# A stage of expert layers: a smaller read-back ring and two earlier steps in its table rounds

## The chip, the cores and the metric

The program runs on one core of a Trainium2 chip, in one launch. The time is device microseconds of that core. Five engines run side by side, each in its own order: PE (TensorE, matrix products), DVE (VectorE), ACT (ScalarE), POOL (GpSimd, here only starting gathers) and SP (SyncE, here only starting transfers). They wait for each other through semaphores.

## The reference, cut to what matters

The reference runs two blocks of layers. The change touches one stage: PEER of the first block's first layer, 8 product-key heads over 16,384 single-neuron experts, for 512 tokens.

```python
q = (hb @ wq).reshape(tc, PEER_HEADS, 2, PEER_HALF)
s = jnp.einsum('thpk,hpnk->thpn', q, keys)
s_top, i_top = lax.top_k(s, PEER_TOPK)
cand = s_top[:, :, 0, :, None] + s_top[:, :, 1, None, :]
best, pos = lax.top_k(cand.reshape(tc, PEER_HEADS, -1), PEER_TOPK)
g = jax.nn.softmax(best.astype(jnp.float32), -1).astype(hb.dtype)
act = jax.nn.gelu(jnp.einsum('td,thed->the', hb, u[eid]), approximate=False)
return jnp.einsum('the,thed->td', g * act, v[eid])
```

## The kernel before, in words

The stage is `first_experts`. Three of its four token tiles (384 tokens) are worked densely: every expert's product is computed and weighted by a table that is zero where the expert was not picked. The fourth tile gathers its 128 picks a token. Each engine's instructions are written by a class (`ExpertsVector`, `ExpertsTensor`, `ExpertsScalar`, `ExpertsSync`, `ExpertsPool`), as one list in program order. There is no scheduler: an engine works its list in that order, and a wait at one instruction holds all behind it. The 128 blocks of 128 experts are worked in rounds, first 128 up rounds, then 128 down rounds.

An **up round** r of each engine:

- PE (`products_u`): 24 matmuls of block r into a PSUM bank (high part of the weights by high and low hidden states, low part by the high ones). Then, where a table group belongs to the round, `table_of`: eight matmuls, four tokens' tables of expert weights.
- ACT: `gelu(r)` empties the bank, `split_high(r + 3)` rounds the block three ahead to its high part, `shares` scales the first key's one-hot rows of the four tokens of a group by their weights ("hot rows", L3297, tile `hot_weighted`), `table_out` copies a finished group out of PSUM.
- DVE: `split_low(r + 3)` subtracts the high part (L2925), `equal` makes the one-hot rows of one group (L3058, tile `equal`), and then come *pieces*: parts of the top-16 selection at first, later multiply-adds of the gathered tile. A budget of nanoseconds fixes at build time which pieces stand in which round.

The 96 groups belong to rounds 32 to 115: one a round, two in the twelve even rounds 60 to 82. `equal` has two buffers and `hot_weighted` two.

The waits between them: `gelu(r)` and `split_high(r + 3)` wait for the products of block r; `split_low(r + 3)` for `split_high(r + 3)`; the products of block r + 3 for `split_low(r + 3)`. `shares(g)` waits for `equal(g)`; `table_of(g)` for `shares(g)` and for an emptied bank; `equal(g)` for the table of group g - 2, whose buffer it takes.

A **down round** r: PE adds one block's weighted activations times its output vectors (18 matmuls in halves of 512 columns). DVE's list is `split_weights(r + 2)`, `weigh(r + 3)` (activations times table), `split_low` of the block three ahead, pieces. ACT's is the block's high part, then the high part of the weighted activations. The activations of 108 blocks don't stay on chip: they were written to DRAM in the up rounds and are read back by SP into the ring `ge_in`, beside the tables (`load_w`, 1536 KB every eight rounds) and the blocks (`load_unit`, 1024 KB every two rounds). SP starts these at the end of even rounds, one after another, on one queue.

Of the kernel before, what the change touches and what calls it, by code (L numbers as in the profile page):

```python
# [16 lines left out]
P = 128  # L17
# [2753 lines left out]
def peer(nc, G, layer, col, tiles, mod=None, mixed=None):  # L2771
# [81 lines left out]
PAUSE_FROM = 120  # L2853
STAY, RING, GE_SLOTS = 20, 4, 5
GROW_AT = 40
QUERY_ROUNDS = range(120, 124)

E_SIGNALS = (
    "high_done low_done scored gelu_done ge_stored_0 ge_stored_1 ge_landed_0 ge_landed_1 ge_landed_2 ge_landed_3 ge_landed_4 score_ready score_v score_s "
    "h_turned h_kept sel_step shift_ready exp_ready sel_ready sel_turned table_ready eq_ready hot_ready w_ready w_out "  # L2860
# [5 lines left out]
class Experts:  # L2866


    def __init__(self, G, S, B, mod, turn_no):
        self.G, self.S, self.B, self.mod, self.turn_no = G, S, B, mod, turn_no  # L2870
        self.ge_stored = (S.ge_stored_0, S.ge_stored_1)
        self.ge_landed = (S.ge_landed_0, S.ge_landed_1, S.ge_landed_2, S.ge_landed_3, S.ge_landed_4)
        self.w_stored, self.w_landed = (S.w_stored_0, S.w_stored_1), (S.w_landed_0, S.w_landed_1)
        self.mod_landed = (S.mod_landed_0, S.mod_landed_1)
        self.at = B.at
# [20 lines left out]
    def tables_in(self, r):  # L2896

        return [g for g in range(TABLES) if TABLE_ROUND[g] == r]

    def equals_in(self, r):  # L2900

        return [g for g in range(TABLES) if r == (TABLE_ROUND[g - 2] if g >= 2 else TABLES_AT - 1)]

# [15 lines left out]
class ExpertsVector(Experts):  # L2919
# [158 lines left out]
    def weigh(self, dve, r):  # L3078
        S, B = self.S, self.B
        n, j = self.weights_of(r)  # L3080
        m = (r - STAY) // 2
        if r < STAY:
            dve.wait_ge(S.gelu_done, self.expert(r) + 1)
        elif r % 2 == 0:
            dve.wait_ge(self.ge_landed[m % GE_SLOTS], 16 * (m // GE_SLOTS + 1))
        if j == 0:
            dve.wait_ge(self.w_landed[n % 2], 16 * (n // 2 + 1))
        if r >= 1:
            dve.wait_ge(S.aw_split, r)
        ge = self.gelu_at(self.expert(r)) if r < STAY else B.ge_in[:, m % GE_SLOTS, r % 2, :]  # L3090
        w = B.w_in[:, n % 2, :, j * BLOCK:(j + 1) * BLOCK]
        dve.tensor_tensor(B.aw[:, :].rearrange("p (b t) -> p b t", t=BLOCK), ge.rearrange("p (b t) -> p b t", t=BLOCK), w,
                          ALU.mult).then_inc(S.aw_done, 1)
# [11 lines left out]
    def run(self, dve):  # L3105
# [11 lines left out]
        for r in range(N_KEYS):  # L3117
            at["now"] = r
            if r < N_KEYS - 1:
                self.split_low(dve, r + LEAD)  # L3120
            for g in self.equals_in(r):
                self.equal(dve, g)
            left += self.up_budget(r)
            while left > 0:
                left -= next(pieces, left)
# [145 lines left out]
class ExpertsScalar(Experts):  # L3271
# [53 lines left out]
    def run(self, act):  # L3325
# [12 lines left out]
        for r in range(N_KEYS):  # L3338
            if r == N_KEYS - 1:
                self.high_weights(act, 0)  # L3340
                self.high_weights(act, 1)
            self.gelu(act, r)
            if r in (0, 2):
                keep_rows(r // 2)
            self.split_high(act, r + LEAD)
            for g in self.tables_in(r + 1):
                self.shares(act, g)
            for k in range(len(TILES)):
                if r == at[f"shift{k}"]:
                    act.wait_ge(S.shift_ready, k + 1)  # L3350
                    act.activation(B.ex[:, :, :], B.shift[:, :, :], ACT.Exp).then_inc(S.exp_ready, 1)
            u = self.mod_unit(r)
            if u is not None:
                mod.part_out(act, u, S.parts_ready, S.parts_out, S.sums_ready)
                if u == mod.hi - 1:
                    mod.out(act, S.sums_ready, S.mod_out)
            for g in self.tables_in(r - 1):
                self.table_out(act, g)
            self.gates(act, r)
# [21 lines left out]
class ExpertsSync(Experts):  # L3381
# [7 lines left out]
    def load_ge(self, sp, m):  # L3389
        B = self.B  # L3390
        if m >= GE_SLOTS:
            sp.wait_ge(self.S.aw_done, STAY + 2 * (m - GE_SLOTS + 1))
        sp.dma_start(B.ge_in[:, m % GE_SLOTS, :, :], B.ge_dram[:, 2 * m:2 * m + 2, :]).then_inc(self.ge_landed[m % GE_SLOTS], 16)

# [9 lines left out]
    def run(self, sp):  # L3404
# [5 lines left out]
        for p in range(UNITS_U):  # L3410
# [14 lines left out]
            if p == UNITS_U - 2:  # L3425
                assert stored == BLOCKS
                sp.wait_ge(S.table_ready, DT)
                for b in range(2):
                    sp.wait_ge(self.ge_stored[b], 16 * (N_KEYS - STAY) // (2 * UJ))
                for m in range(GE_SLOTS):  # L3430
                    self.load_ge(sp, m)
                for b in range(2):
# [3 lines left out]
        for q in range(UNITS_U):  # L3436
            r = UJ * (q + 1)
            sp.wait_ge(S.pv_done, r)
            if UNITS_U + q + E_SLOTS < 2 * UNITS_U:
                self.load_unit(sp, UNITS_U + q + E_SLOTS)  # L3440
            if GE_SLOTS <= (r - STAY) // 2 + GE_SLOTS < (N_KEYS - STAY) // 2:
                self.load_ge(sp, (r - STAY) // 2 + GE_SLOTS)
            n = (r - KEPT) // 8 + 2
# [50 lines left out]
def first_experts(nc, G, mixed, mod):  # L3494
# [31 lines left out]
    B.v_rows = room(65, 16).take("chosen_v", [P, V_SLOTS, D], F32)  # L3526
    B.ge_in = room(81, 15).take("gelu_in", [P, GE_SLOTS, 2, DW], F32)
    B.stage = room(16, 16).take("pair_weights_out", [P, 2, N_KEYS, BLOCK], F32)
# [2740 lines left out]
```

## Time and profile before

| | us |
|---|---|
| median of 3 runs | 3691.3 |
| lowest and highest | 3688.0, 3693.93 |
| the profiled execution's own time | 3688.0 |
| its span, first to last instruction | 3686.2 |

| engine | busy us | share of the span |
|---|---|---|
| PE | 3516.4 | 95% |
| DVE | 2731.1 | 74% |
| ACT | 1690.3 | 46% |
| POOL | 348.6 | 9% |

The shares are averages over the whole program. The stage of the change is about a third of it, from 474 us to 1703 us of the span by the first and last split of a block. The profile page's slices show PE at 9 or 8 tenths in that time, and DMA at 5 to 9 tenths.

### The profile page before, as it was taken

Reading aid. Unit: us, or ns where it says so; the run is one execution under the profiler, and the core shown is the slowest. Engines: PE = TensorE matmul, PEld = TensorE weight load, DVE = VectorE, ACT = ScalarE, POOL = GpSimd, SP = SyncE. Lnnn points to the kernel's source line nnn. Section 1 sums busy time; section 2 is a strip of 40 time slices with the busy share of each in tenths; the row PEclk is TensorE's granted clock in tenths of the full one; section 3 lists DMA queues with packets and bytes.
Section 4 is the critical chain, followed back from the end, with each engine's and each line's share of the span. In section 5 each row is a group of like instructions: output and inputs, shape, how many; then the busy total and the mean of one; then the engine's idle time right before and its main releaser. Section 6 shows DMA issues by size and latency. Waiting matters only on the chain. (4 is left out here: it accounts for less than half of the span.)

```text
span 3686.2 us, 56123 instructions
## 1 busy us (share of the span) xinstructions
PE 3516.4 (95%) x21807; PEld 3143.1 (85%) x21807; DVE 2731.1 (74%) x5467; ACT 1690.3 (46%) x3033; POOL 348.6 (9%) x274
## 2 busy tenths in 40 slices
PE   7999999989999999998999999999997899989899
PEld 6777998989998888887778999988886889988798
DVE  4557379988885888887546987778887677767775
ACT  4343333556663333334543444443334545564554
POOL 0000000014443333330000000000000000000000
PEclk9999999999999999999999999999998999999999
DMA  5133357569998999995124765556664214432143
GB/s 229 71 115 137 138 194 300 173 224 340 371 375 296 333 391 370 377 357 186 56 86 156 233 220 172 169 197 243 242 245 165 98 63 169 186 142 109 69 183 137
DMA packets 184072, 766.75 MB, mean 208 GB/s; under 512 B 23360, under 2 KB 70976, under 8 KB 133888
## 3 DMA queue, kind: packets, MB, share of 16 engines
q1 hardware_dynamic: 146944, 628.92, 47.3%
q0 software_dynamic: 36864, 134.23, 9.4%
q8 instruction: 175, 2.87, 0.3%
q14 instruction: 89, 0.73, 0.1%
HBM read 696.24 MB, written 66.85 MB: 207 GB/s over the span
## 5 line engine op out<-in xcount | busy, mean ns | idle before, releaser
L2925 DVE TENSOR_TENSOR expert_ring_low<-expert_ring,expert_high 128x1024 fp32r<-128x1024 f32 x256 | 312.9, 1222 | 143.5 <-ACT expert_high L3283 137.2
L3283 ACT ACTIVATE expert_high<-expert_ring 128x1024 fp32r<-128x1024 f32 x256 | 270.6, 1057 | 276.2 <-PE ps L3217 264.0
L2192 ACT ACTIVATE expert_high<-expert_ring 128x1024 fp32r<-128x1024 f32 x256 | 270.6, 1057 | 211.3 <-PE ps L2119 211.3
L1922 DVE TENSOR_TENSOR expert_ring_low<-expert_ring,expert_high 128x1024 fp32r<-128x1024 f32 x256 | 311.6, 1219 | 70.7 <-ACT expert_high L2192 70.7
L3178 PE MATMUL ps<-hidden_high,expert_high 128*128 128x384 f32 x1024 | 352.6, 344 | 0.0
L3179 PE MATMUL ps<-hidden_low,expert_high 128*128 128x384 f32 x1024 | 344.4, 336 | 0.0
L3180 PE MATMUL ps<-hidden_high,expert_ring_low 128*128 128x384 f32 x1024 | 344.0, 336 | 0.0
L2088 PE MATMUL ps<-peer_hT_high_peer,expert_high 128*128 128x256 f32 x1024 | 293.9, 287 | 0.6 <-DVE expert_ring_low L1922 0.5
L2089 PE MATMUL ps<-peer_hT_low,expert_high 128*128 128x256 f32 x1024 | 287.0, 280 | 0.0
L2090 PE MATMUL ps<-peer_hT_high_peer,expert_ring_low 128*128 128x256 f32 x1024 | 287.0, 280 | 0.0
L3484 POOL DMA_INDIRECT x<-in_peer_rows,spots x128 | 171.1, 1336 | 971.0 <-ACT mod_next L2378 558.8
L3217 PE MATMUL ps<-expert_high,weighted_high 128*128 128x512 f32 x768 | 237.7, 391 | 9.4 <-DVE weighted_low L3098 9.4
L3217 PE MATMUL ps<-expert_ring_low,weighted_high 128*128 128x512 f32 x768 | 237.0, 390 | 0.0
L3217 PE MATMUL ps<-expert_high,weighted_low 128*128 128x512 f32 x768 | 237.0, 390 | 0.0
L5596 PE MATMUL ps<-hT_high,units_high 128*128 128x256 f32 x704 | 200.2, 284 | 0.0
L5596 PE MATMUL ps<-hT_low,units_high 128*128 128x256 f32 x704 | 199.5, 283 | 0.0
L5596 PE MATMUL ps<-hT_high,weight_ring_low 128*128 128x256 f32 x704 | 199.4, 283 | 0.0
L3490 POOL DMA_INDIRECT chosen_v<-in_peer_v,spots x128 | 171.1, 1336 | 263.2 <-DVE x L3048 246.9
L2088 PEld LDWEIGHTS ps<-peer_hT_high_peer,expert_high 128*128 128x128 f32 x1024 | 194.4, 190 | 1.2 <-DVE expert_ring_low L1922 1.2
L219 DVE TENSOR_TENSOR weight_ring_low<-weight_ring,units_high 128x1024 fp32r<-128x1024 f32 (+1 forms) x148 | 166.9, 1189 | 38.3 <-ACT units_high L210 38.1
L3178 PEld LDWEIGHTS ps<-hidden_high,expert_high 128*128 128x128 f32 x1024 | 194.1, 190 | 0.8 <-issue 0.8
L2089 PEld LDWEIGHTS ps<-peer_hT_low,expert_high 128*128 128x128 f32 x1024 | 194.7, 190 | 0.0
(790 smaller groups left out, 9616.4 us busy)
## 6 DMA issues: line engine op xcount, KB each, us to landing
expert_ring<-in_peer_u SPq DMA_DIRECT2D x128, 1024.0 KB
expert_ring<-in_peer_v SPq DMA_DIRECT2D x128, 1024.0 KB
weight_ring<-in_ffn_w_up SPq DMA_DIRECT2D x22, 2048.0 KB, 7.3
weight_ring<-in_w_in SPq DMA_DIRECT2D x14, 2048.0 KB, 7.8
weight_ring<-in_w_mod SPq DMA_DIRECT2D x12, 2048.0 KB, 8.6
mod_slot<-in_w_mod SPq DMA_DIRECT2D x12, 2048.0 KB, 10.4
pair_weights<-pair_weights_out SPq DMA_DIRECT2D x24, 1024.0 KB
pair_weights_in<-pair_weights SPq DMA_DIRECT2D x15, 1536.0 KB, 15.6
```

What stands on the lines that cost most here:

```text
L1922: dve.tensor_tensor(piece(low, n), piece(raw, n), high[:, n % LEAD, :].bitcast(F32), ALU.subtract).then_inc(low_done, 1)
L2088: pe.matmul(o, b[:, s], hT_h[:, c, :], start=(c == 0), stop=False)
L2089: pe.matmul(o, b[:, s], hT_l[:, c, :], start=False, stop=False)
L2090: mm = pe.matmul(o, lo[:, s], hT_h[:, c, :], start=False, stop=(c == DC - 1))
L2192: act.activation(high[:, n % LEAD, :], piece(raw, n), ACT.Identity).then_inc(high_done, 1)
L2925: dve.tensor_tensor(self.piece(G.e_low, n), self.piece(G.e_raw, n), G.e_high[:, n % LEAD, :].bitcast(F32), ALU.subtract).then_inc(self.S.l ...
L3178: pe.matmul(o, b[:, s], B.hs[0][:, c, 0:DW], start=(c == 0), stop=False)
L3179: pe.matmul(o, b[:, s], B.hs[1][:, c, 0:DW], start=False, stop=False)
L3180: mm = pe.matmul(o, lo[:, s], B.hs[0][:, c, 0:DW], start=False, stop=(c == DC - 1))
L3217: mm = pe.matmul(G.ps[:, 2 * t + h, :], (B.ah, B.al)[x][:, r % 3, t * P:(t + 1) * P], v[y][:, h * 512:(h + 1) * 512], start=(r == 0 and (x ...
L3283: act.activation(G.e_high[:, n % LEAD, :], self.piece(G.e_raw, n), ACT.Identity).then_inc(S.high_done, 1)
L5596: mm = pe.matmul(G.ps[:, k % 8, 0:SEQ], w[x][:, c, q * P:(q + 1) * P], self.hT[y][:, c, :], start=(c == 0 and (x, y) == PASSES[0]), stop=( ...
```

## The change: what it does

Three things.

1. `ge_in` had five slots of two rounds' activations (384 KB each). It now has two slots of four rounds (768 KB each). A load is started at the end of every fourth round, for the rounds four later, where before one was started every second round for the rounds ten later.
2. On DVE, `equal(g)` stood behind `split_low` in the round of group g - 2, mostly two rounds ahead of its own. It now stands ahead of `split_low` in the round before its own.
3. On ACT, `shares` of the next round's groups stood behind `gelu(r)` and `split_high(r + 3)`. It now stands ahead of both. The round is the same.

```diff
--- before.py
+++ after.py
@@ -2851,12 +2851,12 @@
 U_SLOTS, V_SLOTS = 3, 4
 EARLY_NS, TABLE_NS, PICKS_NS, DOWN_NS = 3900, 3300, 2200, 1450
 PAUSE_FROM = 120
-STAY, RING, GE_SLOTS = 20, 4, 5
+STAY, RING = 20, 4
 GROW_AT = 40
 QUERY_ROUNDS = range(120, 124)
 
 E_SIGNALS = (
-    "high_done low_done scored gelu_done ge_stored_0 ge_stored_1 ge_landed_0 ge_landed_1 ge_landed_2 ge_landed_3 ge_landed_4 score_ready score_v score_s "
+    "high_done low_done scored gelu_done ge_stored_0 ge_stored_1 ge_landed_0 ge_landed_1 score_ready score_v score_s "
     "h_turned h_kept sel_step shift_ready exp_ready sel_ready sel_turned table_ready eq_ready hot_ready w_ready w_out "
     "w_stored_0 w_stored_1 w_landed_0 w_landed_1 aw_done ah_done aw_split pv_done spots_ready dotted gated coef_ready summed "
     "mod_landed_0 mod_landed_1 parts_ready parts_out sums_ready mod_out rows_landed x_landed grow_ready grow_out q_landed k_landed q_high q_low cols_landed scales_set shifts_set")
@@ -2868,8 +2868,7 @@
 
     def __init__(self, G, S, B, mod, turn_no):
         self.G, self.S, self.B, self.mod, self.turn_no = G, S, B, mod, turn_no
-        self.ge_stored = (S.ge_stored_0, S.ge_stored_1)
-        self.ge_landed = (S.ge_landed_0, S.ge_landed_1, S.ge_landed_2, S.ge_landed_3, S.ge_landed_4)
+        self.ge_stored, self.ge_landed = (S.ge_stored_0, S.ge_stored_1), (S.ge_landed_0, S.ge_landed_1)
         self.w_stored, self.w_landed = (S.w_stored_0, S.w_stored_1), (S.w_landed_0, S.w_landed_1)
         self.mod_landed = (S.mod_landed_0, S.mod_landed_1)
         self.at = B.at
@@ -2896,10 +2895,6 @@
     def tables_in(self, r):
 
         return [g for g in range(TABLES) if TABLE_ROUND[g] == r]
-
-    def equals_in(self, r):
-
-        return [g for g in range(TABLES) if r == (TABLE_ROUND[g - 2] if g >= 2 else TABLES_AT - 1)]
 
     def weights_of(self, r):
 
@@ -3078,16 +3073,16 @@
     def weigh(self, dve, r):
         S, B = self.S, self.B
         n, j = self.weights_of(r)
-        m = (r - STAY) // 2
+        m = (r - STAY) // 4
         if r < STAY:
             dve.wait_ge(S.gelu_done, self.expert(r) + 1)
-        elif r % 2 == 0:
-            dve.wait_ge(self.ge_landed[m % GE_SLOTS], 16 * (m // GE_SLOTS + 1))
+        elif r % 4 == 0:
+            dve.wait_ge(self.ge_landed[m % 2], 16 * (m // 2 + 1))
         if j == 0:
             dve.wait_ge(self.w_landed[n % 2], 16 * (n // 2 + 1))
         if r >= 1:
             dve.wait_ge(S.aw_split, r)
-        ge = self.gelu_at(self.expert(r)) if r < STAY else B.ge_in[:, m % GE_SLOTS, r % 2, :]
+        ge = self.gelu_at(self.expert(r)) if r < STAY else B.ge_in[:, m % 2, r % 4, :]
         w = B.w_in[:, n % 2, :, j * BLOCK:(j + 1) * BLOCK]
         dve.tensor_tensor(B.aw[:, :].rearrange("p (b t) -> p b t", t=BLOCK), ge.rearrange("p (b t) -> p b t", t=BLOCK), w,
                           ALU.mult).then_inc(S.aw_done, 1)
@@ -3116,10 +3111,10 @@
         pieces, left = chain(self.select(dve, step), self.sparse(dve, step)), 0
         for r in range(N_KEYS):
             at["now"] = r
+            for g in self.tables_in(r + 1):
+                self.equal(dve, g)
             if r < N_KEYS - 1:
                 self.split_low(dve, r + LEAD)
-            for g in self.equals_in(r):
-                self.equal(dve, g)
             left += self.up_budget(r)
             while left > 0:
                 left -= next(pieces, left)
@@ -3339,12 +3334,12 @@
             if r == N_KEYS - 1:
                 self.high_weights(act, 0)
                 self.high_weights(act, 1)
+            for g in self.tables_in(r + 1):
+                self.shares(act, g)
             self.gelu(act, r)
             if r in (0, 2):
                 keep_rows(r // 2)
             self.split_high(act, r + LEAD)
-            for g in self.tables_in(r + 1):
-                self.shares(act, g)
             for k in range(len(TILES)):
                 if r == at[f"shift{k}"]:
                     act.wait_ge(S.shift_ready, k + 1)
@@ -3388,9 +3383,9 @@
 
     def load_ge(self, sp, m):
         B = self.B
-        if m >= GE_SLOTS:
-            sp.wait_ge(self.S.aw_done, STAY + 2 * (m - GE_SLOTS + 1))
-        sp.dma_start(B.ge_in[:, m % GE_SLOTS, :, :], B.ge_dram[:, 2 * m:2 * m + 2, :]).then_inc(self.ge_landed[m % GE_SLOTS], 16)
+        if m >= 2:
+            sp.wait_ge(self.S.aw_done, STAY + 4 * (m - 1))
+        sp.dma_start(B.ge_in[:, m % 2, :, :], B.ge_dram[:, 4 * m:4 * m + 4, :]).then_inc(self.ge_landed[m % 2], 16)
 
     def load_w(self, sp, n):
         B = self.B
@@ -3427,8 +3422,8 @@
                 sp.wait_ge(S.table_ready, DT)
                 for b in range(2):
                     sp.wait_ge(self.ge_stored[b], 16 * (N_KEYS - STAY) // (2 * UJ))
-                for m in range(GE_SLOTS):
-                    self.load_ge(sp, m)
+                self.load_ge(sp, 0)
+                self.load_ge(sp, 1)
                 for b in range(2):
                     sp.wait_ge(self.w_stored[b], 16 * BLOCKS // 2)
                 self.load_w(sp, 0)
@@ -3438,8 +3433,8 @@
             sp.wait_ge(S.pv_done, r)
             if UNITS_U + q + E_SLOTS < 2 * UNITS_U:
                 self.load_unit(sp, UNITS_U + q + E_SLOTS)
-            if GE_SLOTS <= (r - STAY) // 2 + GE_SLOTS < (N_KEYS - STAY) // 2:
-                self.load_ge(sp, (r - STAY) // 2 + GE_SLOTS)
+            if r % 4 == 0 and 2 <= (r - STAY) // 4 + 1 < (N_KEYS - STAY) // 4:
+                self.load_ge(sp, (r - STAY) // 4 + 1)
             n = (r - KEPT) // 8 + 2
             if r >= KEPT and (r - KEPT) % 8 == 0 and n < W_LOADS:
                 self.load_w(sp, n)
@@ -3524,7 +3519,7 @@
     B.at = {}
     B.scores = room(64, 32).take("key_scores", [P, 4, 2 * PEER_HEADS, N_KEYS], F32)
     B.v_rows = room(65, 16).take("chosen_v", [P, V_SLOTS, D], F32)
-    B.ge_in = room(81, 15).take("gelu_in", [P, GE_SLOTS, 2, DW], F32)
+    B.ge_in = room(81, 12).take("gelu_in", [P, 2, 4, DW], F32)
     B.stage = room(16, 16).take("pair_weights_out", [P, 2, N_KEYS, BLOCK], F32)
     hots = room(32, 12)
     B.eq = hots.take("equal", [P, 2, 2, TOKS, P], F32)
```

DVE's list in the up rounds with one group each, before (L2925 is `split_low`, L3058 `equal`, L3027 and L3048 are pieces on a gathered row):

```order
L2925 TENSOR_TENSOR expert_ring_low<-expert_ring,expert_high 128x1024
L3058 TENSOR_TENSOR equal_4885<-iota,pair_table_4911 128x1024
L3048 SCALAR_TENSOR_TENSOR x<-chosen_v_4882,coefs_4917,x 128x1024
L3027 SCALAR_TENSOR_TENSOR x,dots_4915<-x,hidden_rows_4887 128x1024
L2925 TENSOR_TENSOR expert_ring_low<-expert_ring,expert_high 128x1024
L3058 TENSOR_TENSOR equal_4885<-iota,pair_table_4911 128x1024
```

And the same place now, where line numbers are five lower:

```order
L3053 TENSOR_TENSOR equal_4885<-iota,pair_table_4911 128x1024
L2920 TENSOR_TENSOR expert_ring_low<-expert_ring,expert_high 128x1024
L3043 SCALAR_TENSOR_TENSOR x<-chosen_v_4882,coefs_4917,x 128x1024
L3022 SCALAR_TENSOR_TENSOR x,dots_4915<-x,hidden_rows_4887 128x1024
L3053 TENSOR_TENSOR equal_4885<-iota,pair_table_4911 128x1024
L2920 TENSOR_TENSOR expert_ring_low<-expert_ring,expert_high 128x1024
```

The equal has moved from behind the low half to ahead of it, and is that of the very next round's group.

ACT's list at the same time, before (L3290 is `gelu`, L3283 `split_high`, L3297 `shares`, L3306 `table_out`):

```order
L3290 ACTIVATE gelu_out_4912<-ps 128x384
L3283 ACTIVATE expert_high<-expert_ring 128x1024
L3297 ACTIVATE hot_weighted_4886<-equal_4885,pair_table_4911 128x128 x4
L3306 ACTIVATE pair_weights_out_4884<-ps 128x128x4
L3290 ACTIVATE gelu_out_4912<-ps 128x384
```

And now:

```order
L3292 ACTIVATE hot_weighted_4886<-equal_4885,pair_table_4911 128x128 x4
L3285 ACTIVATE gelu_out_4912<-ps 128x384
L3278 ACTIVATE expert_high<-expert_ring 128x1024
L3301 ACTIVATE pair_weights_out_4884<-ps 128x128x4
L3292 ACTIVATE hot_weighted_4886<-equal_4885,pair_table_4911 128x128 x4
```

The hot rows, which wait for an equal, now stand ahead of the gelu and the high half of their round.

SP's list in the down rounds, before (each `expert_ring` row is the end of two rounds):

```order
L3387 DMA expert_ring<-in_peer_v 128x2048
L3393 DMA gelu_in_4883<-gelu_first 128x768
L3387 DMA expert_ring<-in_peer_v 128x2048
L3393 DMA gelu_in_4883<-gelu_first 128x768
L3401 DMA pair_weights_in_4906<-pair_weights 128x24x128
```

And now:

```order
L3382 DMA expert_ring<-in_peer_v 128x2048 x2
L3388 DMA gelu_in_4883<-gelu_first 128x1536
L3396 DMA pair_weights_in_4906<-pair_weights 128x24x128
L3382 DMA expert_ring<-in_peer_v 128x2048 x2
L3388 DMA gelu_in_4883<-gelu_first 128x1536
```

Every second read-back is gone, and those left are twice as wide. The bytes are the same.

## Rows read from the trace of the kernel before

**Rows 1.** The page's first line.

```profile
span 3686.2 us, 56123 instructions
```

**Rows 2.** Groups by line (columns: busy and mean ns; idle before, releaser): the hot rows.

```profile
L3297 ACT ACTIVATE hot_weighted<-equal,pair_table 128x128 f32<-128x128 f32 x384 | 122.2, 391 | 64.5 <-DVE equal L3058 64.5
```

**Rows 3.** Windows: length, busy us of each engine (instructions), PE clock, DMA share, GB/s.

```profile
656.72:790.00 133.28, 124.14 (x760) 122.66 (x759) 129.94 (x346) 78.03 (x169) 2.66 (x3) 0.97 0.53 176
790.00:960.00 170.00, 160.13 (x997) 157.62 (x996) 135.89 (x151) 106.02 (x257) 76.75 (x53) 0.97 0.91 329
960.00:1121.39 161.39, 161.39 (x1024) 161.39 (x1023) 142.14 (x153) 99.80 (x230) 79.31 (x56) 1.00 0.98 375
656.72:1121.39 464.67, 445.66 (x2777) 441.66 (x2776) 407.97 (x648) 283.85 (x655) 158.71 (x111) 0.98 0.83 301
```

**Rows 4.** Windows, same stretch: DVE low halves (L2925) alone, then equals (L3058) alone.

```profile
656.72:1121.39 464.67, 102.58 (x85) 0.98 0.83 301
...
656.72:1121.39 464.67, 115.83 (x96) 0.98 0.83 301
```

**Rows 5.** Waits in that stretch (total us, times, longest us), PE's, then DVE's.

```profile
PE ps L3203 <- ACT hot_weighted L3297: 13.1, 6, 5.7
PE ps L3203 <- ACT pair_weights_out L3306: 5.7, 9, 2.5
...
DVE expert_ring_low L2925 <- ACT expert_high L3283: 42.1, 47, 2.5
```

**Rows 6.** Timeline of a PE-bound round (start us, length): ACT, then DVE.

```profile
1018.92 0.47 ACT L3290 ACTIVATE gelu_out<-ps 128x384 f32<-128x384 f32 x1
1019.29 1.05 ACT L3283 ACTIVATE expert_high<-expert_ring 128x1024 fp32r<-128x1024 f32 x1
1020.24 1.26 ACT L3297 ACTIVATE hot_weighted<-equal,pair_table 128x128 f32<-128x128 f32 x4
1021.41 0.58 ACT L3306 ACTIVATE pair_weights_out<-ps 128x512 f32<-128x512 f32 x1
...
1020.38 1.22 DVE L2925 TENSOR_TENSOR expert_ring_low<-expert_ring,expert_high 128x1024 fp32r<-128x1024 f32 x1 [0.40 <-ACT expert_high L3283]
1021.52 1.22 DVE L3058 TENSOR_TENSOR equal<-iota,pair_table 128x1024 f32<-128x1024 f32 x1
1022.65 1.22 DVE L3027 SCALAR_TENSOR_TENSOR x<-x,hidden_rows 128x1024 f32<-128x1024 f32 x1
```

**Rows 7.** Timeline: an equal, and the hot rows that waited for it.

```profile
823.27 1.22 DVE L3058 TENSOR_TENSOR equal<-iota,pair_table 128x1024 f32<-128x1024 f32 x1
...
824.52 1.28 ACT L3297 ACTIVATE hot_weighted<-equal,pair_table 128x128 f32<-128x128 f32 x4 [1.26 <-DVE equal L3058]
```

**Rows 8.** Timeline, PE: two product matmuls nine hundred ns apart, after a wait.

```profile
877.62 0.52 PE L3179 MATMUL ps<-hidden_low,expert_high 128*128 128x384 f32 x1
...
878.58 0.52 PE L3179 MATMUL ps<-hidden_low,expert_high 128*128 128x384 f32 x1
```

**Rows 9.** One line's instructions (min/median/max ns, first and last start us): tables, exponentials.

```profile
L3203 PE MATMUL ps<-hot_weighted,equal x768: 272/275/552, 665.2 to 1125.5; 128*128 128x128 f32 x192
...
L3351 ACT ACT_TABLE_LOAD  x4: 1283/1283/1283, 529.6 to 754.7; - x4
```

**Rows 10.** Timeline, DVE, second half of the stage: weigh, low half, next weigh.

```profile
1435.99 0.56 DVE L3092 TENSOR_TENSOR weighted<-gelu_in,pair_weights_in 128x384 f32<-128x384 f32 x1
1437.18 1.23 DVE L2925 TENSOR_TENSOR expert_ring_low<-expert_ring,expert_high 128x1024 fp32r<-128x1024 f32 x1 [0.64 <-ACT expert_high L3283]
...
1440.11 0.56 DVE L3092 TENSOR_TENSOR weighted<-gelu_in,pair_weights_in 128x384 f32<-128x384 f32 x1
```

**Rows 11.** By tile: landing of pair_weights_in loads; then DVE's waits for gelu_in_peer.

```profile
DMA to landing us min/median/max: 12.8/15.6/25.5
...
  DMA gelu_in_peer<-gelu_peer: 11.5, 9
```

**Rows 12.** Windows: the turn between the two halves of the stage.

```profile
1170.00:1190.00 20.00, 12.56 (x56) 10.92 (x55) 6.43 (x10) 4.88 (x8) 0.00 (x0) 0.83 1.01 299
```

## The prediction

> **What bounds the kernel now.** I read the page's span [rows 1], then windows over the up rounds in which tables are made, then the waits there, then the timeline of single rounds. The stretch from 656.72 to 1121.39 us begins with the low half that precedes the first equal and ends with that of round 114: 84 rounds, because the 96 groups [rows 4] stand one to a round except in twelve rounds of two. It takes 464.67 us, 5.5 us a round, and PE is busy for 445.66 of them [rows 3]. In its last third PE is never idle: 1024 instructions are 32 rounds of 24 products and 8 table matmuls, so a PE round is 161.39 / 32 = 5.04 us. In its first third DVE is: 129.94 of 133.28 us. Over the whole stretch DVE is busy 407.97 and idle 56.7 us [rows 3], 42.1 of these waiting for ACT's high half [rows 5]. So PE and DVE share the bound, 5.04 against 408 / 84 = 4.86 us a round, and ACT, busy 283.85 us, has room. The reader is to see in [rows 3] that DVE has only 12% to give: what makes it wait in every round becomes the time.
>
> That works before because the waits reach back over rounds. The hot rows ahead of round r's high half on ACT need an equal that DVE made two of its rounds earlier, and DVE may lag without anyone noticing.
>
> **The reordered table steps.** Nothing is added or removed. What changes is who waits within one round. DVE now starts round r with the equal of round r + 1. ACT starts with the hot rows made from that same equal, then gelu(r), then the high half r + 3. DVE's next instruction is the low half r + 3, which needs that high half. Behind it are queued all of DVE's pieces and the next equal, and nothing else can start the next hot rows. This is a closed ring of two engines in every one of the 84 rounds, whatever PE does. Its length from the start of the equal to the start of the low half:
>
> - equal to hot rows: 824.52 - 823.27 = 1.25 us [rows 7]
> - four hot rows to what follows them on ACT: 1021.41 - 1020.24 = 1.17 [rows 6]
> - gelu to high half: 1019.29 - 1018.92 = 0.37 [rows 6]
> - high half to low half: 1020.38 - 1019.29 = 1.09 [rows 6]
>
> Together 3.88 us, of which the equal itself is 1.13 (1022.65 - 1021.52) [rows 6], so DVE idles 2.75 us more than its work needs. In a round of two groups the second equal costs DVE 1.13 as before and the ring grows by the 1.17 of its hot rows: 0.04 more, 0.5 us over twelve.
>
> 84 x 2.75 = 231 us of new DVE waiting. The old 56.7 us of DVE idleness in the stretch [rows 3] were waits for PE's pace, and go, because PE will now be ahead. So the stretch grows by 231 + 0.5 - 56.7 = 175 us, to 640 us, 7.6 a round. One exponential falls in the stretch and makes ACT change its table; the load back to gelu, 1.28 us [rows 9], now stands in the ring between hot rows and gelu: +1.3. Total 176.
>
> What does not add: table_out stands behind the high half and runs (0.58 us) [rows 6] while DVE does its low half and pieces. The equal's own wait, for the table of two groups before, is met a round ago. PE needs 5.04 us of 7.6. The reverse cover goes too: what is late next is PE, which waits some 2.5 us in each round for hot rows, off the ring.
>
> At the far end PE gets something back. The last table matmul starts at 1125.5 [rows 9], 4.1 us after the low half at 1121.39. In the ring the last hot rows are done 1.46 us before the low half starts (3.88 - 1.25 - 1.17) and the table some 0.3 later, so about 1.2 before: PE enters the last twelve rounds 5.3 us closer. DVE has no equals there and keeps up. Up rounds: 176 - 5 = **+171 us**. Bounds of this term: if every old DVE wait stayed, 231; if the three steps between the engines were each 0.1 us shorter than read, 84 x 0.3 = 25 less, 146. I take 171, near the rows.
>
> **The turn to the down rounds.** PE is busy 12.56 of 20 us there, and waits for transfers running at 299 GB/s [rows 12]. Ahead of the first tables in the queue stood 5 x 384 KB of read-backs, now 2 x 768: 0.4 MB less, 1.3 us. I take -1, bounds -2 and 0.
>
> **The smaller ring in the down rounds.** A round is 1440.11 - 1435.99 = 4.1 us [rows 10]. DVE weighs one block 0.1 us before ACT takes the high half which a finished PE round releases (the low half at 1437.18 less 1.09). So DVE comes to the first block of a new slot 2 x 4.1 - 0.1 = 8.1 us after the round end that starts its load. PE itself needs the result after four rounds, 16.5 us. Behind the weigh DVE has 0.5 us of it and then low half, piece and the weights' low part, 1440.11 - 1437.18 = 2.9, so a load landing within 16.5 - 3.4 = 13.1 us costs PE nothing; DVE's waits up to there are in its slack of a couple of rounds. The trace names no landing for these loads. It names that of the tables, which stand directly behind a block and a read-back: 15.6 us median, 25.5 longest [rows 11], for 1024 + 384 + 1536 = 2944 KB from the release of the block. Block and wide read-back are 1792 KB, 0.61 of that: 9.5 us median, 15.5 longest. Most loads are then late for DVE by one or two us and in time for PE. I count three of the 25 loads at 2 us or a little more, where the norm rows and a 2 MB unit are in the same queue: **+6**. Bounds: 0, and 25 x 2.4 = 60 if each landed as late as the latest. The next stage has just this ring, with narrower rows, and DVE waits for it 11.5 us in nine times [rows 11], nearer to the low end.
>
> **Sum.** 3688.0 (the profiled execution's own time, which is the lowest of three and 3.3 under their median of 3691.3) + 171 - 1 + 6 = 3864; against the median, 2 us more: **3866 us**, 4.7% slower.
>
> **Rivals.**
>
> *PE's clock becomes the bound.* PE will idle about 2.5 us in each round. After such a wait the trace has products 0.32 us apart (three in 0.96 us) [rows 8] where 24 of them take about 4.1 us, 0.17 each, of a 5.04 us round (the eight table matmuls the other 0.9, by my estimate): the half level, 1.2 GHz. A round wholly at it would be 24 x 0.32 + 2 x 0.9 = 9.5 us, above the ring's 7.6, and 84 x 1.9 = 160 us more: 4025. Against it: the granted clock is 0.97 over 790 to 960 us, with nine waits up to 2.5 us and others in the up rounds [rows 3, 5]; 0.03 off the mean is 10 us at the half level, so it comes back within a round. A round with a part of its products cold stays near 7 us and inside the ring. Chance 0.05.
> The Trainium skill, "TensorE: Matmul & The Clock Gate", section "HAM oscillation — how this bites in real kernels", says that a loop whose every turn has an idle gap of PE can start every burst throttled. By it this rival's condition holds in all 84 rounds; the trace has such a drop, but also the return, so the sum stays and the clock column should fall.
>
> *The read-back bounds the down rounds.* If transfers slow down as a whole, each of the 25 loads costs PE up to 2.4 us: +60 in place of +6, 3920. For it: the DMA share is 0.98 at the end of the up rounds [rows 3]. Against it: [rows 11]. Chance 0.08.
>
> *Faster: tables come earlier.* PE waited 13.1 us for hot rows and 5.7 for table_out in the stretch [rows 5], and 0.03 of clock over 303 us [rows 3] is 18 us at half rate, 9 us lost. With hot rows ahead of gelu all of it could go: 3691 - 28 = 3663. It needs DVE to have the equal ready before ACT arrives. ACT waited 64.5 us for equals even when they stood two rounds ahead [rows 2]. Decisive is whether DVE reaches the equal before ACT reaches the hot rows; DVE's place behind its pieces excludes that. Chance 0.02.
>
> *No effect.* The waits fall into idleness that exists: only possible if 2.75 us a round fitted into DVE's 56.7 / 84 = 0.7. About 3690. Chance 0.01.
>
> The forecast has 0.84. Its own range, with the step lengths off by 5% each way (12 us) and the ring term 0 to 25, is 3848 to 3895; to hold 8 in 10 with the second rival partly in, **3848 to 3905**. A measurement here tells changes above 0.2%, 7 us: faster 0.02, same 0.01, slower 0.97.
>
> **What would show it.** Right: DVE's low half waits for ACT's high half about 2.7 us in each table round, 210 to 230 us in all, and ACT waits for equals nearly as often as there are groups; the rounds of one group take about 7.4 us (the ring's 3.88, the low half's 1.14, two pieces of 1.2); PE waits for hot rows in most rounds, and the PE clock column dips between 660 and 1300 us; the turn comes 170 us later. In the down rounds DVE waits for `gelu_in`, 20 to 60 us in all, PE under 15. Wrong: if ACT seldom waits for equals, the ring isn't closed; if PE is busy throughout the table rounds at a clock near 0.5, the first rival; if PE's waits in the down rounds exceed 30 us, the second.

## The result and the profile after

| | before | after |
|---|---|---|
| median of the runs, us | 3689.8 (4 runs) | 3869.9 (4 runs) |
| lowest and highest | 3688.0, 3693.9 | 3869.2, 3871.1 |
| ratio, 95% interval | | 1.0487 [1.0469, 1.0505] |
| profiled span | 3686.2 | 3867.0 |

The change makes the kernel 4.9% slower, 180 us. The page's first line, PE's busy time and its clock in forty slices:

```profile
span 3867.0 us, 56069 instructions
PE 3578.5 (93%) x21807; PEld 3185.3 (82%) x21807; DVE 2730.3 (71%) x5467; ACT 1691.7 (44%) x3033; POOL 344.2 (9%) x274
PEclk8999999888899999999999999999999899999999
```

PE is busy 62 us longer than before for the same 21807 matmuls (3516.4), and the clock row shows why: eights in the slices of the table rounds, where before nearly all were nines. The rest of the loss is idle time.

**The table rounds.** The window from the low half ahead of the first changed equal to that of round 114, to set against the last line of [rows 3] (length, then busy us of PE, its weight loads, DVE, ACT and POOL, PE clock, DMA share, GB/s):

```profile
659.11:1299.28 640.17, 510.69 (x2809) 490.51 (x2808) 410.63 (x647) 284.58 (x659) 158.46 (x112) 0.91 0.62 223
```

640.2 us where there were 464.7. DVE's work is the same, 410.6 against 408.0, but it now idles 229.5 us and not 56.7. PE idles 129.5 us at a mean granted clock of 0.91. The waits in that window, DVE's, ACT's and PE's (total us, times, longest):

```profile
DVE expert_ring_low L2920 <- ACT expert_high L3278: 224.7, 83, 4.1
...
ACT hot_weighted L3292 <- DVE equal L3053: 341.2, 84, 8.5
...
PE ps L3198 <- ACT hot_weighted L3292: 108.9, 62, 4.8
PE ps L3198 <- ACT pair_weights_out L3301: 20.6, 11, 2.5
```

The reader is to see the pair in the first two lines. DVE waits for ACT's high half in 83 rounds, and ACT for DVE's equal in all 84. Before, DVE waited 47 times for 42.1 us [rows 5]. One round of it in the timeline (start us, length), DVE, ACT and PE:

```profile
1174.24 1.23 DVE L3053 TENSOR_TENSOR equal<-iota,pair_table 128x1024 f32<-128x1024 f32 x1
1178.13 1.23 DVE L2920 TENSOR_TENSOR expert_ring_low<-expert_ring,expert_high 128x1024 fp32r<-128x1024 f32 x1 [2.67 <-ACT expert_high L3278]
...
1175.50 1.28 ACT L3292 ACTIVATE hot_weighted<-equal,pair_table 128x128 f32<-128x128 f32 x4 [4.29 <-DVE equal L3053]
1176.68 0.47 ACT L3285 ACTIVATE gelu_out<-ps 128x384 f32<-128x384 f32 x1
1177.05 1.05 ACT L3278 ACTIVATE expert_high<-expert_ring 128x1024 fp32r<-128x1024 f32 x1
...
1183.68 1.27 PE L3198 MATMUL ps<-hot_weighted,equal 128*128 128x128 f32 x8 [2.20 <-ACT hot_weighted L3292]
```

The equal starts at 1174.24, the hot rows at 1175.50, gelu at 1176.68, the high half at 1177.05, the low half at 1178.13: steps of 1.26, 1.18, 0.37 and 1.08, together 3.89 us. DVE stands still for 2.67 of them. PE waits 2.2 us for the next hot rows meanwhile, off the ring. The hot rows' line over the whole program, to set against [rows 2]:

```profile
L3292 ACT ACTIVATE hot_weighted<-equal,pair_table 128x128 f32<-128x128 f32 x384 | 121.4, 390 | 341.2 <-DVE equal L3053 341.2
```

341 us of waiting where there were 64.5: every group's hot rows now wait.

**Where the 180.8 us of span lie.** Four points mark it. After, the table matmuls' last start and the first and last of the down rounds (last two columns of times: first and last start):

```profile
L3198 PE MATMUL ps<-hot_weighted,equal x768: 272/275/582, 666.5 to 1298.2; 128*128 128x128 f32 x192
...
L3212 PE MATMUL ps<-expert_high,weighted_high x768: 389/389/763, 1356.3 to 1894.7; 128*128 128x512 f32 x192
L3212 PE MATMUL ps<-expert_ring_low,weighted_high x768: 389/389/628, 1357.3 to 1895.2; 128*128 128x512 f32 x192
```

The same down rounds before:

```profile
L3217 PE MATMUL ps<-expert_high,weighted_high x768: 387/389/763, 1183.2 to 1712.1; 128*128 128x512 f32 x192
L3217 PE MATMUL ps<-expert_ring_low,weighted_high x768: 389/389/628, 1184.2 to 1712.6; 128*128 128x512 f32 x192
```

| from | to | before | after | difference |
|---|---|---|---|---|
| start | low half before the first changed equal | 656.7 | 659.1 | +2.4 |
| there | last table matmul | 468.8 | 639.1 | +170.3 |
| there | first down matmul | 57.7 | 58.1 | +0.4 |
| there | last low-part down matmul | 529.4 | 538.9 | +9.5 |
| there | end | 1973.6 | 1971.8 | -1.8 |

The last table matmul before is in [rows 9]. Nothing was changed in the first and the last part. They differ by as much as two executions of this kernel do.

### The profile page after: what moved, and what is told of

Same layout as the page of the kernel before. It is cut to its first block and busy times, and to the rows that moved or that the text cites. A ratio compares the mean times of both kernels' runs of the same rounds, so it can differ in the third digit from the quotient of the medians.

```text
span 3867.0 us, 56069 instructions
## 1 busy us (share of the span) xinstructions
PE 3578.5 (93%) x21807; PEld 3185.3 (82%) x21807; DVE 2730.3 (71%) x5467; ACT 1691.7 (44%) x3033; POOL 344.2 (9%) x274
## 3 DMA queue, kind: packets, MB, share of 16 engines
q1 hardware_dynamic: 143056, 628.91, 44.8%
## 5 line engine op out<-in xcount | busy, mean ns | idle before, releaser
L3173 PE MATMUL ps<-hidden_high,expert_high 128*128 128x384 f32 x1024 | 368.0, 359 | 0.0
L3174 PE MATMUL ps<-hidden_low,expert_high 128*128 128x384 f32 x1024 | 357.1, 349 | 0.0
L3175 PE MATMUL ps<-hidden_high,expert_ring_low 128*128 128x384 f32 x1024 | 356.4, 348 | 0.0
L3292 ACT ACTIVATE hot_weighted<-equal,pair_table 128x128 f32<-128x128 f32 x384 | 121.4, 390 | 341.2 <-DVE equal L3053 341.2
L3212 PE MATMUL ps<-expert_high,weighted_high 128*128 128x512 f32 x768 | 238.3, 392 | 16.2 <-DVE weighted_low L3093 16.2
L3198 PE MATMUL ps<-hot_weighted,equal 128*128 128x128 f32 x768 | 127.5, 315 | 129.5 <-ACT hot_weighted L3292 108.9
L3198 PEld LDWEIGHTS ps<-hot_weighted,equal 128*128 128x128 f32 x768 | 112.8, 207 | 149.6 <-issue 126.9
L3173 PEld LDWEIGHTS ps<-hidden_high,expert_high 128*128 128x128 f32 x1024 | 205.5, 201 | 0.8 <-issue 0.8
L3174 PEld LDWEIGHTS ps<-hidden_low,expert_high 128*128 128x128 f32 x1024 | 204.8, 200 | 0.0
L3175 PEld LDWEIGHTS ps<-hidden_high,expert_ring_low 128*128 128x128 f32 x1024 | 203.2, 198 | 0.0
```

Of the source, the lines that this page charges most:

```text
L3173: pe.matmul(o, b[:, s], B.hs[0][:, c, 0:DW], start=(c == 0), stop=False)
L3174: pe.matmul(o, b[:, s], B.hs[1][:, c, 0:DW], start=False, stop=False)
L3175: mm = pe.matmul(o, lo[:, s], B.hs[0][:, c, 0:DW], start=False, stop=(c == DC - 1))
L3212: mm = pe.matmul(G.ps[:, 2 * t + h, :], (B.ah, B.al)[x][:, r % 3, t * P:(t + 1) * P], v[y][:, h * 512:(h + 1) * 512], start=(r == 0 and (x ...
```

## The experiments

All numbers are medians, and the ratios are against runs of the kernel before on the same chip.

### e1: the two table steps without the smaller ring

```diff
-            if r < N_KEYS - 1:
-                self.split_low(dve, r + LEAD)
-            for g in self.equals_in(r):
+            for g in self.tables_in(r + 1):
                 self.equal(dve, g)
+            if r < N_KEYS - 1:
+                self.split_low(dve, r + LEAD)
...
+            for g in self.tables_in(r + 1):
+                self.shares(act, g)
             self.gelu(act, r)
...
             self.split_high(act, r + LEAD)
-            for g in self.tables_in(r + 1):
-                self.shares(act, g)
```

> The two table steps moved, the read-back ring left at five slots of two rounds. Theory (the closed ring of DVE and ACT costs the up rounds, the smaller read-back ring only the down rounds): the whole loss of the up rounds and none of the down rounds, +171 us or about 3861. Rival (the smaller read-back ring has a part in the up rounds, through the queue or SP): clearly less than +165.

Measured: 3864.3 us against 3691.5, +173; ratio 1.0471 [1.0455, 1.0487]. A window of the table rounds, and DVE's waits in it:

```profile
659.00:1299.00 640.00, 510.70 (x2808) 490.54 (x2806) 412.39 (x656) 282.90 (x656) 159.14 (x112) 0.91 0.62 222
...
DVE expert_ring_low L2925 <- ACT expert_high L3283: 224.6, 83, 4.1
```

DVE is busy 412.4 of 640 us and waits 224.6 us in 83 rounds, as in the changed kernel (224.7). The up rounds' loss belongs to the two steps. The smaller ring has no part in it.

### e2: only the equal moved

```diff
-            if r < N_KEYS - 1:
-                self.split_low(dve, r + LEAD)
-            for g in self.equals_in(r):
+            for g in self.tables_in(r + 1):
                 self.equal(dve, g)
+            if r < N_KEYS - 1:
+                self.split_low(dve, r + LEAD)
```

> Only DVE's step moved: the equal of the next round ahead of the low half. ACT still has gelu and high half ahead of the hot rows. Theory: the high half of a round then waits only for hot rows of the round before, the ring is not closed, and the time is that of the kernel before within 5 us. Rival (an equal made only one round ahead is late by itself, and PE waits for the hot rows): PE waits of half a us to one us a round, +40 to +80 us.

Measured: 3684.0 us against 3691.5; ratio 0.9980 [0.9971, 0.9989]. Not only no loss but 7 us less, a little more than the 5 expected at most. The rival is out. The table rounds' window, and PE's waits between 640 and 1125 us:

```profile
640.00:1116.00 476.00, 463.27 (x2921) 455.65 (x2914) 428.29 (x730) 293.93 (x670) 165.75 (x114) 1.00 0.82 303
...
PE ps L3203 <- ACT hot_weighted L3297: 10.1, 12, 2.0
PE ps L3203 <- ACT pair_weights_out L3306: 2.4, 3, 1.2
```

Against [rows 5] the longest wait for hot rows is 2.0 us and not 5.7, those for table_out are 2.4 us and not 5.7, and the granted clock is 1.00 where the stretch before had 0.98. The long stall of the kernel before lies at an exponential of the selection. ACT there, then PE, and a window around the stall's end (the clock is the third number from the end):

```profile
761.09 0.31 ACT L3351 ACTIVATE best_exp<-best_shift 128x128 f32<-128x128 f32 x1 [5.13 <-DVE best_shift L2953]
...
765.06 2.04 PE L3203 MATMUL ps<-hot_weighted,equal 128*128 128x128 f32 x8 [5.67 <-ACT hot_weighted L3297]
...
763.00:771.00 8.00, 5.94 (x22) 5.97 (x23) 8.00 (x6) 6.23 (x15) 0.00 (x0) 0.57 0.45 182
```

With the equals two rounds ahead, ACT could run a round ahead of DVE. It came to the exponential early and stood there 5.13 us for a value that DVE had not made yet, with gelu, the high half and the next hot rows behind it in its list. In e2's trace ACT first has to wait 3.21 us for the newer equal of its hot rows and comes to the same exponential when its value, made at 760.91 us (760.76 before), is already there. Part of what the earlier equals cost was this stall of PE and the half rate around and after its end, 0.43 x 8 = 3.4 us of full-rate work at most. The clock fell three times in the stretch before, at most 8.5 us of full-rate work in all, and never in e2's. This rests on one trace of each kernel, and e2's is the fastest of its eleven executions (3677.6 us); how the 7 us divide between stalls and clock is not shown.

### Only the hot rows moved

The third of the single steps cannot run. For the first group, for the second group of a double round and for the group after it, the old order makes the equal in the very round before its use, *behind* the low half. With the hot rows ahead of the high half, the low half waits for the high half, that for the hot rows, these for the equal, and the equal stands behind the low half: a standstill. This step alone (e3) had been expected to run, between -10 and +12 us of the kernel before; it gave no time. e8 moves the hot rows only where the equal is a whole round older.

### e8: only the hot rows moved, in 57 rounds

```diff
+            ahead = 34 <= r + 1 < 60 or r + 1 >= 85
+            for g in self.tables_in(r + 1):
+                if ahead:
+                    self.shares(act, g)
             self.gelu(act, r)
...
             self.split_high(act, r + LEAD)
             for g in self.tables_in(r + 1):
-                self.shares(act, g)
+                if not ahead:
+                    self.shares(act, g)
```

> The hot rows of the next round ahead of gelu and high half, but only for the groups of rounds 34 to 59 and 85 to 115 (57 rounds), whose equal DVE makes a whole round earlier; DVE's order and the read-back ring as before. Theory: the step itself costs nothing as long as its equal comes from the round before, since what DVE waits for is then bounded by 2.75 us less the pieces in between: -8 to +8 us. Rival (hot rows in front of gelu cost their own 1.17 us a round): 57 x 1.17, +67 us.

Measured: 3697.9 us against 3691.6; ratio 1.0021 [1.0012, 1.0030]. 6 us, inside the bound but at its end: 0.1 us a round, far from the rival's 67. ACT's waits for equals and PE's for hot rows (total us, times, longest):

```profile
ACT hot_weighted L3297 <- DVE equal L3058: 157.9, 74, 4.2
PE ps L3203 <- ACT hot_weighted L3297: 19.4, 16, 6.2
```

ACT waits 74 times for an equal even here. By the theory it costs little because that equal is not held up by what ACT does next. Where the 6 us lie is not shown.

### e4: only the smaller ring

```diff
-    def load_ge(self, sp, m):
...
-        if m >= GE_SLOTS:
-            sp.wait_ge(self.S.aw_done, STAY + 2 * (m - GE_SLOTS + 1))
+        if m >= 2:
+            sp.wait_ge(self.S.aw_done, STAY + 4 * (m - 1))
...
-            if GE_SLOTS <= (r - STAY) // 2 + GE_SLOTS < (N_KEYS - STAY) // 2:
-                self.load_ge(sp, (r - STAY) // 2 + GE_SLOTS)
+            if r % 4 == 0 and 2 <= (r - STAY) // 4 + 1 < (N_KEYS - STAY) // 4:
+                self.load_ge(sp, (r - STAY) // 4 + 1)
```

> Only the read-back ring of two slots of four rounds. Theory: up rounds as before, +6 to +12 us in the down rounds: DVE waits about 50 us for gelu_in, PE some 10. Rival (the waits came from the shifted times of the changed kernel): within 3 us of before.

Measured: 3700.7 us against 3691.5; ratio 1.0027 [1.0017, 1.0037], +9. Waits in the down rounds:

```profile
DVE weighted L3091 <- DMA gelu_in<-gelu_first: 44.8, 14, 6.8
PE ps L3216 <- DVE weighted_low L3097: 15.1, 6, 6.2
```

DVE waits 44.8 us for read-backs that never made it wait before, and PE 15.1 us where it waited 9.4. With e1's +173 this makes 182, for the 180 of the whole change: the two parts add up.

### e7: the smaller ring, with its load ahead of the block's

```diff
+            if r % 4 == 0 and 2 <= (r - STAY) // 4 + 1 < (N_KEYS - STAY) // 4:
+                self.load_ge(sp, (r - STAY) // 4 + 1)
             if UNITS_U + q + E_SLOTS < 2 * UNITS_U:
                 self.load_unit(sp, UNITS_U + q + E_SLOTS)
-            if r % 4 == 0 and 2 <= (r - STAY) // 4 + 1 < (N_KEYS - STAY) // 4:
-                self.load_ge(sp, (r - STAY) // 4 + 1)
```

> Only the smaller read-back ring, as in e4, but its load is started ahead of the block's load and not behind it. Theory (the read-back lands late because 1024 KB stand ahead of it in the queue): landing falls from 8 to 5 us in the median, DVE's waits for gelu_in go to under 15 us in all, and the time returns to that of before within 3 us. Rival (the queue as a whole is full, and the block is then late in its place): no gain against e4, with ACT waiting for expert_ring.

Measured: 3692.1 us against 3694.1; ratio 0.9997 [0.9988, 1.0006]. The 9 us are gone. DVE's waits for the read-backs and their landing, and ACT's waits for a block:

```profile
  DMA gelu_in<-gelu_first: 14.1, 7
DMA to landing us min/median/max: 4.0/4.4/11.3
...
ACT expert_high L3282 <- DMA expert_ring<-in_peer_v: 7.6, 2, 5.0
```

Landing falls to 4.4 us in the median (8.2 in the changed kernel), and DVE's waits to 14.1 us. The blocks, now second, make ACT wait 7.6 us, against 5.1 in e4 and 12.2 before. With five slots the same place behind 1024 KB on the queue cost nothing, and with two slots the place ahead of them costs nothing. So it was the two together, the short lead and the place, that cost the 9 us.

### e5: both table steps, only where PE was never idle

```diff
+            for g in self.tables_in(r + 1):
+                if TABLE_ROUND[g] >= 85:
+                    self.equal(dve, g)
             if r < N_KEYS - 1:
                 self.split_low(dve, r + LEAD)
             for g in self.equals_in(r):
-                self.equal(dve, g)
+                if TABLE_ROUND[g] < 85:
+                    self.equal(dve, g)
```

and the same split between the two places of `shares` on ACT.

> Both table steps moved, but only for the groups of rounds 85 to 115, where PE was never idle before; read-back ring as before. Theory: 31 rounds at 2.75 us of new DVE waiting are 85 us, less the 17 us that DVE idled there (155.14 - 137.75) and about 5 at the far end: +63 us. Rival (the ring only costs where DVE was already the bound): near 0.

Measured: 3756.1 us against 3694.1; ratio 1.0173 [1.0155, 1.0191], +62. DVE's waits there:

```profile
DVE expert_ring_low L2925 <- ACT expert_high L3287: 85.9, 33, 2.7
```

85.9 us of waiting, 2.67 at the most, for the 85 expected. The ring costs its length less the idleness that DVE had before, also in rounds in which PE had never waited.

### e6: a third of PE's products left out

```diff
-            pe.matmul(o, b[:, s], B.hs[1][:, c, 0:DW], start=False, stop=False)
+            if not TABLES_AT <= r <= TABLE_ROUND[-1]:
+                pe.matmul(o, b[:, s], B.hs[1][:, c, 0:DW], start=False, stop=False)
```

> The changed kernel without the product of the low hidden states by the high weights in rounds 32 to 115, so a third of PE's product matmuls is left out there. Theory (the ring holds neither PE nor its clock): the same time as the changed kernel, 3870 within 8 us. Rival (PE at its half clock bounds a part of the rounds): 84 x 8 matmuls x 0.17 us at least, 115 us less, or as much of it as PE bounds.

Measured: 3870.1 us, ratio 1.0476 [1.0457, 1.0495], against 3869.9 us and 1.0487 [1.0469, 1.0505] for the changed kernel: the same within the intervals. The table rounds' window:

```profile
659.00:1299.00 640.00, 432.89 (x2135) 410.37 (x2134) 410.63 (x647) 285.02 (x660) 158.13 (x111) 0.84 0.62 224
```

PE is busy 433 us where it was 511, at a clock of 0.84, and the stretch is 640 us as before. Neither PE's work nor its clock bounds a table round of the changed kernel.

### e9: gelu taken out of the ring

The edit against e1:

```diff
+            self.gelu(act, r)
+            if r in (0, 2):
+                keep_rows(r // 2)
             for g in self.tables_in(r + 1):
                 self.shares(act, g)
-            self.gelu(act, r)
-            if r in (0, 2):
-                keep_rows(r // 2)
             self.split_high(act, r + LEAD)
```

> As e1 (both table steps moved, read-back ring as before), but on ACT gelu stands ahead of the hot rows, and only the high half behind them. The closed ring is then shorter by gelu's 0.37 us. Theory (a round is the ring's length and the pieces): 84 x 0.37 = 31 us less than e1, 3833, and DVE's wait for the high half 2.3 us and not 2.67. Rival (the loss has to do with gelu's bank or PE's pace): e1's time, or a change of another size.

Measured: 3828.2 us; ratio 1.0368 [1.0352, 1.0383], 36 us less than e1. One round, DVE then ACT:

```profile
1107.44 1.22 DVE L3058 TENSOR_TENSOR equal<-iota,pair_table 128x1024 f32<-128x1024 f32 x1
1110.95 1.23 DVE L2925 TENSOR_TENSOR expert_ring_low<-expert_ring,expert_high 128x1024 fp32r<-128x1024 f32 x1 [2.29 <-ACT expert_high L3283]
...
1108.70 1.28 ACT L3297 ACTIVATE hot_weighted<-equal,pair_table 128x128 f32<-128x128 f32 x4 [2.77 <-DVE equal L3058]
1109.88 1.04 ACT L3283 ACTIVATE expert_high<-expert_ring 128x1024 fp32r<-128x1024 f32 x1
```

The equal at 1107.44 and the low half at 1110.95 are 3.51 us apart, 0.38 less than 3.89, and DVE waits 2.29. That makes 84 x 0.38 = 32 us. Most of the other 4 fits the two loads of gelu's function table, which left the ring with it (1.42 us each, see the exponential below, so 2.8); the last one is within the runs' spread.

### e10: a version that beats both

```diff
-                for m in range(GE_SLOTS):
-                    self.load_ge(sp, m)
                 for b in range(2):
                     sp.wait_ge(self.w_stored[b], 16 * BLOCKS // 2)
                 self.load_w(sp, 0)
                 self.load_w(sp, 1)
+                for m in range(GE_SLOTS):
+                    self.load_ge(sp, m)
```

on top of e2.

> As e2 (only the equal moved, ahead of the low half and one round before its use), and at the turn to the down rounds the first two loads of tables are started ahead of the five read-backs, which are first needed twenty rounds later. Theory (PE's wait of 7.4 us at the turn is for tables that have 1920 KB of read-backs ahead of them in the queue): at some 300 GB/s up to 6 us less wait, 3 to 6 us less than e2, 3678 to 3681. Rival (the tables land late for another reason, the block loads ahead or their own small packets): as e2, 3684.

Measured: 3676.4 us against 3688.3; ratio 0.9966 [0.9954, 0.9977], 12 us faster than the kernel before. That is some 4 us more than e2 gained (ratio 0.9980 [0.9971, 0.9989]), at the edge of what the two intervals can tell apart. PE's wait at the turn:

```profile
PE ps L3217 <- DVE weighted_low L3098: 2.4, 1, 2.4
```

2.4 us where it was 7.4, in line with it. The tables had waited in the queue behind read-backs that are needed twenty rounds later.

## Why the prediction was right, by its steps

- **What bounds, and the closed ring.** The ring came as predicted: steps of 1.25, 1.17, 0.37 and 1.09 us were read, 1.26, 1.18, 0.37 and 1.08 measured, and 2.67 us of DVE idleness in all but two rounds. PE's waits, which lie off the ring, were put too high: some 2.5 us a round were predicted, 129.5 us in 73 waits were measured, 1.5 a round, because PE was busy 65 us longer in the stretch than before, up to 56 of it from spells at the half clock. The chip runs say the ring is the cause: the equal's step alone costs nothing (e2), that of the hot rows next to nothing in the 57 rounds tried (e8), both together all of it (e1), a ring shorter by 0.38 us gives back that much a round (e9), and taking away PE's work gives back nothing (e6).
- **231 us less the old 56.7 of idleness.** Predicted 175 us and a stretch of 640; measured 175.5 and 640.2, of which 2.8 us belong to the next step, so 172.7 to this one. e5 repeats the sum on 31 rounds: 63 predicted, 62 measured.
- **The exponential was miscounted.** The step said one falls in the stretch and adds 1.28 us. Two do, in rounds whose low half waits 4.09 us and not 2.67. One of them on ACT:

```profile
692.01 1.28 ACT L3292 ACTIVATE hot_weighted<-equal,pair_table 128x128 f32<-128x128 f32 x4 [4.11 <-DVE equal L3053]
693.30 1.28 ACT L3285 ACT_TABLE_LOAD   x1
694.60 0.49 ACT L3285 ACTIVATE gelu_out<-ps 128x384 f32<-128x384 f32 x1
```

  The load stands between hot rows and gelu, as said, and costs 1.42 us a time, 2.8 in all. The prediction had 1.3 for it, and the ring's own term came out 2 us lower than predicted (172.7 against 174.8). The two misses nearly cancel, and that is luck.
- **PE closer at the far end.** Predicted -5 and +171 in all, measured +170.3 to the last table matmul. It starts 1.1 us before the low half of round 114 (1298.2 against 1299.28); 1.2 were predicted, and before it started 4.1 us after it.
- **The turn.** Predicted -1, measured +0.4. The shorter queue did take 1.1 us off PE's wait. But PE left its last table round at the half rate, which the step did not count:

```profile
1298.00:1308.00 10.00, 10.00 (x51) 10.00 (x50) 8.33 (x9) 5.46 (x9) 4.54 (x3) 0.83 0.67 238
...
PE ps L3212 <- DVE weighted_low L3093: 6.3, 1, 6.3
```

  6.3 us of wait where there were 7.4, and a clock of 0.83 in the first 10 us, 0.17 x 10 = 1.7 us of lost work, where it was 1.00 before. The two make +0.6.
- **The smaller ring.** Predicted +6 with DVE's waits at 20 to 60 us; measured +9.5 in the changed kernel and +9 alone (e4). The loads, their landing and DVE's waits for them:

```profile
L3388 SPq DMA_DIRECT2D gelu_in<-gelu_first x27: 360/432/688, 1342.1 to 1863.8; - x27
  DMA gelu_in<-gelu_first: 50.0, 17
DMA to landing us min/median/max: 6.8/8.2/15.1
```

  The landing was estimated at 9.5 us in the median and 15.5 at the longest; 8.2 and 15.1 were measured. DVE's 17 waits are 2.9 us each in the mean, more than the one or two us predicted. The term that was too small is how often a late load reaches PE. The prediction counted three loads at 2 us. PE waited seven times, once at the turn and so six times in the rounds:

```profile
PE ps L3212 <- DVE weighted_low L3093: 16.2, 7, 6.3
```

  16.2 us less 6.3 at the turn are 9.9, where one wait of 1.9 stood before beside the turn's 7.4. That is 8.0 of the 9.5 us. PE was also busy 1.5 us longer in the same products (529.0 against 527.5), for which the trace names no cause.
- **The rivals.** PE's clock fell, to 0.91 over the stretch, about 0.09 x 2 x 640 = 115 us of it at the half level of 1.2 GHz. The Trainium skill, in "TensorE: Matmul & The Clock Gate", section "HAM oscillation — how this bites in real kernels", describes a loop whose every turn has a gap and whose every burst begins throttled. The trace agrees only in part. Read in windows of 1 us, the clock fell 23 times in the 84 rounds. PE waited 73 times, and after most of these waits it stayed at the full clock, as here, where it waited seven times for hot rows, 11.3 us in all and 2.2 at the longest (the clock is the third number from the end):

```profile
1160.00:1210.00 50.00, 38.65 (x228) 36.41 (x226) 31.21 (x34) 21.57 (x49) 17.01 (x13) 1.00 0.73 256
```

  So the throttled start which the prediction took the rule to give in all 84 rounds came in about a quarter of them. e6 shows that the lower clock costs nothing while PE is not the bound. The read-back as the bound of the down rounds did not come about. The gain from earlier hot rows did not either. A smaller gain is to be had by moving the equal alone (7 us, e2, where that rival had 28), and by another way.

The forecast of 3866 is 4 us under the measured 3869.9. Counted as a change it was +175 us on a median of 3691.3, and +180 on 3689.8 was measured. Most of the 5 us between them is the smaller ring (3.5) and the turn (1.4). The prediction's own terms, 176 us, on that median would have given 3867; it took a base 1 us lower.

## What to carry to other kernels

When two in-order engines hand work to each other, count how many rounds back each wait reaches. A wait that reaches back one round is covered by what stands in between; two waits inside one round make a ring, and the time that an engine stands still in it is added to every round, less what that engine idled before: here 2.67 us a round less 0.7. DVE's busy share of 88% in the stretch before did not show it. Before moving a load to a smaller, later ring, look at what stands ahead of it on its queue: here the order of two starts was worth all that the smaller ring cost.

## What the runs showed of the hardware

In these runs the granted clock cost time only where PE was the bound. With a third of its products gone PE ran at 0.84 over 640 us (e6) and the time did not move, while at the turn, where PE was the bound, 1.7 us of lost full-rate work stand beside a stretch that was 0.4 us longer although PE waited 1.1 us less. In the kernel before, PE paid for one stall of 5.7 us twice, as wait and as half rate: 0.57 over the 8 us around its end, at most 3.4 us of full-rate work (e2 has the rows). Waits of up to 2.2 us, one in most rounds, mostly did not bring the clock down: between 1160 and 1210 us of the changed kernel seven of them left it at 1.00, and in its 84 table rounds it fell 23 times.
